# Projection quarters moved from turn 0 of a decoder layer to turns 1 and 2

## The chip, the cores and the metric

The kernel runs on one core of a Trainium2 chip: one launch, one program, the other cores idle. The metric is the time of the whole launch in microseconds of the device; several executions agree within 0.1%, and one execution more was taken with the hardware profiler.

## The reference, cut to what matters

One layer of a hybrid decoder trunk, for 1024 prompt positions and 64 sample positions (8 requests of 8), all in float32, width 1024:

```
xn = RMSNorm(h);  qa,ka,va,qb,kb,vb,ga,gb = split(xn @ w_in)      # 1024 -> 5120
yA = differential attention, 4 heads of 128, T5 bias, RMSNorm per head, @ w_proj_diff
yB = stick-breaking attention, 8 heads of 64,                           @ w_proj_sb
h  = h + (sigmoid(ga) * yA + sigmoid(gb) * yB) @ w_out
h  = h + PEER(RMSNorm(h));  y = RMSNorm(h)
```

PEER scores two sets of 128 keys in each of 8 heads, keeps the best 16 pairs of each head (128 experts a token), and adds gate * gelu(x . u_i) * v_i over them. u and v are tables of 16384 rows of 1024 numbers in HBM, and each token needs 128 rows of each. The projected k and v are outputs too.

## The kernel before, in words

Positions are cut into tiles of 128: eight prompt tiles, and a ninth of 64 sample rows. A first block ("prologue") normalizes all tiles, transposes them into `keyT` and `xT_end`, and projects tiles 0 and 1 with all of `w_in`. The projection of the other seven tiles is left over: it is cut into 70 units (a 512-column chunk c of `w_in` times a tile t), and each unit into four quarters. A quarter is two matmuls of K=128 into one PSUM bank, written in the trace as four records. Chunks come in the order 1, 2, 0, 4, 5, 3 with seven tiles each (28 quarters), then 6, 7, 8, 9 (the gates) for tile 2 alone, one unit each, then the same four chunks for the six other tiles.

The second block is one long list of beats. A turn has `BEATS` = 128 of them; turn t does for tile t, one after another:

- attention, beats 0 to 61 (`MERGE_AT` = 62): scores, exponentials, the stick-breaking scans of `z` and `rest`, transposes of the probabilities and products with v, in pieces laid on beats by hand (`at(beat, piece)`)
- merge, beats 62 to 84 (`KEYS_AT` = 85): 24 blocks of 512 KB of weights against the transposed rows (`branch_a`, `branch_b`, `out`, `query`), through a ring of four slots in `t_big` apart from a few kept blocks. A block is two 512-column matmuls
- routing, beats 85 to 127: VectorE's top-8, match and index operations, which end in the indices `t_idx`.

The experts of tile e are worked off during turn e+1: from beat 6 one u row per token and beat (`u_at`, gathered by GpSimd's indirect DMA, 512 KB, into `t_ring` of nine slots, and dotted by VectorE, `dve_dot`), and 24 beats later one v row per beat (`v_at`), added by VectorE (`dve_add`) or through a diagonal matmul on TensorE (`pe_add`). In turn 1, v rows are VectorE's alone up to beat 85. Turn 0 has no expert rows. An indirect DMA waits until the ring's slot from nine gathers earlier has been used.

Each engine runs its own in-order list, made from the same beats; nothing but semaphores binds the lists. On TensorE the order within a beat is `pe_add`, the pieces, then the quarters of that beat. ScalarE copies a finished unit from PSUM one beat after its fourth quarter (`act_quarter`, L1682) and stores it one beat later (`act_store`, L1689). When a quarter j ends its group, ScalarE also asks for quarter j of the next group's weights, 512 KB into the room that this quarter has just left (L1677), so the next group's first quarter waits for a transfer that starts three quarters before it:

```
pe.wait_ge(s_bw[j], 16 * (GROUP_OF[unit] + 1))
for k in range(2):
    m = nc.tensor.matmul(ps[0:height(t), bank_of(unit), :], xT_of(t, 2 * j + k, 2 * j + k + 1)[:, 0, :],
                         b_weights(j)[:, k, :], start=(j == 0 and k == 0), stop=(j == 3 and k == 1))
```

`quarter_beats` says on which beat each of the 280 quarters lies; `quarters` turns it round, and `beside_routing`, `bank_of`, `units_before` and `stored` are worked out from it. Users of a unit wait on its store: SyncE loads q, k, v and gates of tile t with `sp.wait_ge(*stored(c, t))` in `sync_attend`, and turn 3 onwards waits for all quarters.

Of the kernel before, what the change touches and what calls it, by code (L numbers as in the profile page):

```python
# [54 lines left out]
BEATS = 128  # L55
# [3 lines left out]
JOIN_0 = 2  # L59
MERGE_AT = 62  # L60
PE_GAPS = (65, 68, 74, 75, 81)
KEYS_AT = 85
# [38 lines left out]
def build(nc, a, o):  # L101
# [20 lines left out]
    with ctx:  # L122
# [479 lines left out]
        with ExitStack() as stage:  # L602
# [232 lines left out]


            NQ = 4 * len(B_UNITS)
            quarter_beats = [b for b in range(2, MERGE_AT, 2)] + [b for b in range(MERGE_AT, KEYS_AT, 3)] + [b for b in range(KEYS_AT, KEYS_AT + 26)]
            quarter_beats += [BEATS + b for b in range(MERGE_AT)] + [BEATS + b for b in range(MERGE_AT + 1, MERGE_AT + 20, 2)]
            quarter_beats += [BEATS + b for b in range(KEYS_AT, KEYS_AT + 40)]  # L840
            quarter_beats += sorted([2 * BEATS + b for b in range(JOIN_0 + 1, MERGE_AT)] + [2 * BEATS + b for b in (20, 30, 40)])
            quarter_beats += [2 * BEATS + b for b in range(MERGE_AT + 1, MERGE_AT + 20, 2)] + [2 * BEATS + b for b in range(KEYS_AT, KEYS_AT + 32)]
            assert len(quarter_beats) == NQ
            quarters = {}
# [80 lines left out]
            for u in range(HA):  # L925
                b = 5 + 4 * u
# [14 lines left out]
            for u in range(HA, 8):  # L941
                b = 21 + 9 * (u - HA)
# [1237 lines left out]
```

## Time and profile before

| | |
|---|---|
| median of 3 runs | 3631.15 us (3628.88 to 3632.02) |
| span of the profiled execution | 3780.3 us |
| projection quarters, in the span | 166 to 1108 us |
| turn 0: attention, merge, routing | 162.6 to 232.5, to 306, to 364 us |
| turn 1, first stretch (u rows alone) | 364 to 424 us |
| quarters in turn 0, 1, 2 | 64, 112, 104 |

A span of the profile is some 4% longer than a plain run. Rows name an engine (PE is TensorE, PEld its weight loads, DVE VectorE, ACT ScalarE, POOL GpSimd, SP SyncE), a line of the kernel and what is written from what. L1492 is the quarters' matmul, L1344 that of the merge, L1314 the scores, L1565 the exponential, L1576 and L1579 the sigmoids, L1775 VectorE's taking of scores. PE busy time is modelled and its records overlap a little; the chain of waits has a quarter at 1.72 us, its own records add up to 1.88.

### The profile page before, as it was taken

To read this page: it belongs to the slowest core of one execution; us is meant where nothing else is said; L and a number is where in the kernel's file an instruction comes from. 1 tells how busy PE (TensorE), PEld (TensorE's weight loads), DVE (VectorE), ACT (ScalarE), POOL (GpSimd) and SP (SyncE) were. 2 spreads that over 40 slices of the span, in tenths; PEclk is the share of its full clock that TensorE was granted. 3 is DMA by queue.
4 is the path that set the end of the run, shared out by engine and by line. 5 is a ranking of instruction groups with operands and counts; after the bars stand their busy time and mean duration, and the time that the engine had idled before them with its cause. 6 is when DMAs were issued, how large, how long until landed. Compare 5 with 4: busy or idle time off the path is not lost.

```text
span 3780.3 us, 28653 instructions
## 1 busy us (share of the span) xinstructions
PE 2881.4 (76%) x7810; PEld 1308.4 (35%) x7810; DVE 2661.7 (70%) x5556; ACT 923.6 (24%) x1844; POOL 2330.9 (62%) x2214
## 2 busy tenths in 40 slices
PE   7989879778886677777777777777687767876645
PEld 5644434333333332333233323432243323322211
DVE  4215878798787667687778677866687767667664
ACT  5322211121113211231123122422242214312100
POOL 0001666676666756676677666766777667666775
PEclk9999989899998899889988999889988989989878
DMA  7544999999999999999999999999999999999998
GB/s 240 183 143 164 368 419 418 413 401 418 414 396 362 382 412 371 353 376 414 364 356 373 396 375 356 361 397 381 363 329 392 387 375 389 347 390 348 372 371 318
DMA packets 404599, 1359.62 MB, mean 360 GB/s; under 512 B 47539, under 2 KB 51763, under 8 KB 403290
## 3 DMA queue, kind: packets, MB, share of 16 engines
q0 software_dynamic: 315616, 1148.34, 78.7%
q1 hardware_dynamic: 62162, 163.81, 11.6%
q10 hardware_dynamic: 26664, 45.64, 3.3%
q8 instruction: 65, 1.06, 0.1%
q14 instruction: 92, 0.75, 0.1%
HBM read 1329.82 MB, written 27.80 MB: 359 GB/s over the span
## 4 chain that ended last, share of the span: by engine, by line
PE 24%; POOL 19%; DMA 18%; issue 15%; DVE 12%; another core or an unknown queue 3%; ACT 3%; SPq 1%; DVEq 0%; ACTq 0%; POOLq 0%
POOL t_ring L1255 19%; DMA t_ring<-in_peer_v,t_idx 7%; PE ps L1344 7%; PE ps L1508 6%; PE ps L1492 6%; DMA t_ring<-in_peer_u,t_idx 6%; DVE t_ring L2060 5%; DVE t_acc L2081 3%; DMA t_big<-in_peer_w_query 2%; DMA t_big<-in_w_out 2%; PE ps L1283 1%; PE ps L1314 1%; DMA val<-in_w_in 1%; DMA keyT<-in_cache_k_sb 1%
## 5 line engine op out<-in xcount | busy, mean ns | idle before, releaser
L1508 PE MATMUL ps<-t_ring,t_diag 128*128 128x512 f32 (+1 forms) x2472 | 1314.0, 661 | 480.2 <-DMA t_ring<-in_peer_v,t_idx 379.4
L1255 POOL DMA_INDIRECT t_ring<-in_peer_u,t_idx x1088 | 1143.5, 1051 | 843.8 <-issue 304.1
L1255 POOL DMA_INDIRECT t_ring<-in_peer_v,t_idx x1088 | 1170.4, 1076 | 447.2 <-issue 292.4
L2060 DVE CUSTOM_DVE_ANT_0 t_ring<-t_ring,ps 128x1024 f32<-128x1024 f32 x960 | 1161.8, 1214 | 334.7 <-DMA t_ring<-in_peer_u,t_idx 274.9
L1508 PEld LDWEIGHTS ps<-t_ring,t_diag 128*128 128x128 f32 (+1 forms) x2472 | 459.2, 202 | 1214.6 <-DMA t_ring<-in_peer_v,t_idx 682.8
L2081 DVE SCALAR_TENSOR_TENSOR t_acc<-t_ring,t_wgt,t_acc 128x1024 f32<-128x1024 f32 x469 | 603.7, 1287 | 123.1 <-DMA t_ring<-in_peer_v,t_idx 102.2
L1492 PE MATMUL ps<-val,keyT 128*128 128x512 f32 x800 | 385.1, 617 | 46.7 <-DMA val<-in_w_in 34.8
L1344 PE MATMUL ps<-t_big,t_pTr 128*128 128x512 f32 x696 | 345.0, 641 | 59.4 <-DMA t_big<-in_w_out 20.1
L1700 ACT ACTIVATE t_diag<-ident,t_wgt 128x128 f32<-128x128 f32 x583 | 218.6, 397 | 534.5 <-PE ps L1508 251.4
L1535 ACT COPY t_pTr<-ps 128x512 f32<-128x512 f32 (+3 forms) x216 | 110.5, 512 | 597.2 <-PE ps L1283 389.1
L1492 PEld LDWEIGHTS ps<-val,keyT 128*128 128x128 f32 x800 | 150.7, 197 | 221.6 <-issue 182.5
L1344 PEld LDWEIGHTS ps<-t_big,t_pTr 128*128 128x128 f32 x696 | 135.9, 203 | 257.7 <-issue 146.8
L2060 DVE CUSTOM_DVE_ANT_0 t_ring<-t_ring,t_xn_sb 128x1024 f32<-128x1024 f32 x128 | 155.4, 1220 | 52.0 <-DMA t_ring<-in_peer_u,t_idx 46.0
L1283 PE MATMUL ps<-ident,t_big 128*128 128x128 f32 x576 | 102.2, 292 | 112.1 <-ACT t_pTr L1535 56.4
L1314 PE MATMUL ps<-keyT,t_big 128*128 128x512 f32 (+3 forms) x384 | 170.7, 559 | 9.8 <-ACT t_big L1579 7.0
L1327 PEld LDWEIGHTS ps<-val,t_pTr 128*128 128x128 f32 x864 | 127.1, 219 | 75.9 <-issue 62.8
L1492 PE MATMUL ps<-val,xT_end 128*128 128x512 f32 (+1 forms) x320 | 151.1, 607 | 0.0
L1327 PE MATMUL ps<-val,t_pTr 128*128 128x64 f32 (+1 forms) x864 | 128.1, 301 | 23.8 <-issue 13.9
L1283 PEld LDWEIGHTS ps<-ident,t_big 128*128 128x128 f32 x576 | 72.7, 151 | 192.8 <-issue 121.0
L1682 ACT COPY val<-ps 128x512 f32<-128x512 f32 (+1 forms) x70 | 40.8, 582 | 301.3 <-PE ps L1492 209.0
L1314 PEld LDWEIGHTS ps<-keyT,t_big 128*128 128x128 f32 x384 | 76.2, 215 | 86.0 <-issue 85.6
L1832 DVE TENSOR_TENSOR_SCAN t_big<-t_big 128x128 f32<-128x128 f32 (+7 forms) x64 | 86.7, 1354 | 14.8 <-ACT t_big L1576 13.0
(229 smaller groups left out, 2263.7 us busy)
## 6 DMA issues: line engine op xcount, KB each, us to landing
t_big<-in_peer_w_query SPq DMA_DIRECT2D x72, 512.0 KB
t_big<-in_w_out SPq DMA_DIRECT2D x65, 512.0 KB
val<-in_w_in ACTq DMA_DIRECT2D x52, 512.0 KB
wraw<-in_w_in SPq DMA_DIRECT2D x40, 512.0 KB, 5.6
t_ring<-in_peer_u,t_idx POOLq DMA_INDIRECT x1088
t_ring<-in_peer_v,t_idx POOLq DMA_INDIRECT x1088
t_big<-in_w_proj_sb SPq DMA_DIRECT2D x19, 512.0 KB
proj_d<-val ACTq DMA_DIRECT2D x36, 256.0 KB
```

The lines of the kernel that those rows point to most:

```text
L1255: pool.indirect_dma_start(row(kind, e, s), None, table, bass.IndirectOffsetOnAxis(ap=idx[:, e % 2, s:s + 1], axis=0)).then_inc(s_ring[g % ...
L1283: m = nc.tensor.transpose(ps[:, 6, k * P:k * P + n], blk, ident[0:n, 0:n])
L1314: m = nc.tensor.matmul(scores_of(t, hf)[:, c:c + wide], qz[:, u, hf, :], keyT[:, u, c:c + wide], start=True, stop=True)
L1327: m = nc.tensor.matmul(ps[:, 7, col:col + wide], pTr[:, kb, :], val[:, kb, u * P + hf * 64:u * P + hf * 64 + wide], start=(kb == 0), stop= ...
L1344: m = nc.tensor.matmul(ps[:, 2 + c, :], pTr[:, k, :], half, start=(k == blocks[0]), stop=(k == blocks[1] - 1))
L1492: m = nc.tensor.matmul(ps[0:height(t), bank_of(unit), :], xT_of(t, 2 * j + k, 2 * j + k + 1)[:, 0, :], b_weights(j)[:, k, :], start=(j == ...
L1508: m = nc.tensor.matmul(ps[0:n, c, :], diag[:, v_place[e, s] % NDG, 0:n], row("v", e, s)[:, c * CH:(c + 1) * CH], start=v_first(e, s), stop ...
L1535: act_T.raised_by(nc.scalar.copy(dst, src))
L1700: nc.scalar.activation(diag[:, k % NDG, 0:out_rows(e)], unit[:], ACT.Copy, scale=wgt[:, e % 2, s:s + 1]).then_inc(s_diag, 1)
L1832: nc.vector.tensor_tensor_scan(out=z[:, hf, kw - 1::-1], data0=rest[:, hf, kw - 1::-1], data1=rest[:, hf, kw - 1::-1], initial=1.0, op0=AL ...
L2060: nc.vector.tensor_tensor_reduce(out=row("u", e, s), in0=row("u", e, s), in1=x_row, scale=1.0, scalar=0.0, op0=ALU.mult, op1=ALU.add, accu ...
L2081: m = nc.vector.scalar_tensor_tensor(out=total, in0=row("v", e, s), scalar=wgt[:, e % 2, s:s + 1], in1=total, op0=ALU.mult, op1=ALU.add)
```

## The change

Only the list of beats is different. 280 quarters are done as before, in the same order.

```diff
-            quarter_beats = [b for b in range(2, MERGE_AT, 2)] + [b for b in range(MERGE_AT, KEYS_AT, 3)] + [b for b in range(KEYS_AT, KEYS_AT + 26)]
-            quarter_beats += [BEATS + b for b in range(MERGE_AT)] + [BEATS + b for b in range(MERGE_AT + 1, MERGE_AT + 20, 2)]
+            quarter_beats = [b for b in range(KEYS_AT, KEYS_AT + 28)]
+            quarter_beats += sorted([BEATS + b for b in range(MERGE_AT)] + [BEATS + b for b in range(2, MERGE_AT, 3)])
+            quarter_beats += [BEATS + b for b in range(MERGE_AT + 1, MERGE_AT + 20, 2)]
             quarter_beats += [BEATS + b for b in range(KEYS_AT, KEYS_AT + 40)]
-            quarter_beats += sorted([2 * BEATS + b for b in range(JOIN_0 + 1, MERGE_AT)] + [2 * BEATS + b for b in (20, 30, 40)])
+            quarter_beats += sorted([2 * BEATS + b for b in range(JOIN_0 + 1, MERGE_AT)] + [2 * BEATS + b for b in range(JOIN_0 + 3, MERGE_AT, 3)])
             quarter_beats += [2 * BEATS + b for b in range(MERGE_AT + 1, MERGE_AT + 20, 2)] + [2 * BEATS + b for b in range(KEYS_AT, KEYS_AT + 32)]
```

Counted out, quarters per stage:

| | before | after |
|---|---|---|
| turn 0: attention, merge, routing | 30, 8, 26 | 0, 0, 28 |
| turn 1: attention, merge, routing | 62, 10, 40 | 82, 10, 40 |
| turn 2: attention, merge, routing | 62, 10, 32 | 78, 10, 32 |

As the order is kept, units and switches of groups fall on other beats too: group 1 starts with beat 0 of turn 1 (before: beat 58 of turn 0), group 2 with beat 21 (beat 103 of turn 0), group 3 with beat 42 (20), group 4 with beat 67 (48), and the four groups of one unit and their successor with beats 9, 12, 15, 18 and 21 of turn 2 (before: 117 and 121 of turn 1, 3, 7 and 11 of turn 2).

## Rows read from the trace of the kernel before

**Rows 1.** The page: span, busy tenths in 40 slices, DMA issues.
```profile
span 3780.3 us, 28653 instructions
...
PE   7989879778886677777777777777687767876645
...
DMA  7544999999999999999999999999999999999998
...
val<-in_w_in ACTq DMA_DIRECT2D x52, 512.0 KB
...
proj_d<-val ACTq DMA_DIRECT2D x36, 256.0 KB
```

**Rows 2.** Windows of all engines: stretch, length, busy us, PEclk, DMA share, GB/s.
```profile
162.60:232.50 69.90, 65.72 (x204) 32.04 (x205) 15.25 (x66) 26.34 (x74) 0.00 (x0) 0.95 0.32 117
232.50:306.00 73.50, 64.55 (x169) 29.19 (x168) 6.40 (x7) 10.02 (x15) 0.00 (x0) 0.93 0.48 164
306.00:364.00 58.00, 56.91 (x152) 24.67 (x151) 39.81 (x215) 12.72 (x18) 8.55 (x9) 1.00 0.38 130
364.00:424.00 60.00, 58.53 (x171) 27.78 (x171) 49.26 (x111) 20.24 (x54) 30.49 (x31) 1.00 0.92 326
424.00:503.00 79.00, 63.65 (x170) 28.09 (x168) 68.12 (x96) 18.10 (x33) 57.00 (x54) 0.94 1.02 411
...
730.00:740.00 10.00, 2.99 (x4) 1.48 (x5) 7.93 (x11) 0.00 (x0) 4.89 (x6) 0.50 1.03 421
745.00:920.00 175.00, 137.60 (x366) 61.44 (x366) 154.33 (x250) 44.27 (x91) 122.71 (x111) 0.92 1.02 408
```

**Rows 3.** The chain of waits, 150 to 430 us: start, us, what.
```profile
171.86 1.72 PE ps L1492 x4
...
188.38 1.72 PE ps L1492 x4
...
220.18 5.93 DMA t_big<-proj_d
...
255.16 8.83 PE ps L1344 x16
...
265.71 6.88 PE ps L1344 x16
...
307.86 45.17 PE ps L1492 x104
...
358.62 5.15 PE ps L1492 x12
...
395.51 8.06 DMA val<-in_w_in
```

**Rows 4.** Waits of VectorE, 364 to 424 us: total, times, longest.
```profile
DVE t_big L1775 <- PE ps L1314: 12.2, 5, 7.8
```

**Rows 5.** Timeline of VectorE and ScalarE in turn 0: start, us, engine, line.
```profile
172.01 0.29 DVE L1775 CUSTOM_DVE_ANT_0 t_big<-ps,t_big 128x128 f32<-128x128 f32 x1 [9.11 <-PE ps L1314]
...
172.53 0.40 ACT L1565 ACTIVATE t_big<-t_big,t_nm 128x128 f32<-128x128 f32 x1 [4.99 <-DVE t_nm L1784]
...
199.74 0.28 ACT L1576 ACTIVATE t_big<-ps 128x128 f32<-128x128 f32 x1
...
208.42 0.28 ACT L1576 ACTIVATE t_big<-ps 128x128 f32<-128x128 f32 x1 [0.29 <-DVE ps L1788]
...
305.94 1.65 DVE L1884 MAX8 t_top<-t_big 128x8 f32<-128x128 f32 x8 [27.73 <-ACT t_big L1614]
...
356.26 0.29 DVE L1993 TENSOR_TENSOR t_gate<-t_gexp,t_grec 128x128 f32<-128x128 f32 x1
```

**Rows 6.** Windows of the quarters' matmuls alone (L1492).
```profile
424.00:503.00 79.00, 56.95 (x116) 21.35 (x116) 0.94 1.02 411
745.00:920.00 175.00, 116.15 (x228) 41.79 (x228) 0.92 1.02 408
```

**Rows 7.** Waits of all engines, 745 to 920 us: total, times, longest.
```profile
PE ps L1492 <- DMA val<-in_w_in: 23.5, 14, 3.0
```

## The prediction

> **What bounds the kernel now.** I first read the page's head and its 40 slices [rows 1], to see which stretches differ: up to slice 4 (378 us) TensorE is 7 to 9 tenths busy and the DMA engines 4 to 7; from slice 5 on the DMA engines are at 9 tenths everywhere. So there are two regimes. Then I cut the first 1,110 us, the only ones that hold projection quarters, into stages [rows 2]. Turn 0's attention (162.6 to 232.5 us) and merge (to 306) run with the DMA engines at 0.32 and 0.48; turn 0's routing (to 364) has TensorE busy 56.91 of 58.0 us; the start of turn 1, where only u rows are gathered, has it busy 58.53 of 60.0, with VectorE at 49.26. From 424 us on the DMA share is 1.02 at 408 to 411 GB/s. Third, the chain of waits through turns 0 and 1 [rows 3]: quarter follows quarter on it, 1.72 us each, and all of turn 0's routing is one piece of 45.17 us of quarters; it goes on into turn 1 (358.62 us), where VectorE waits 12.2 us for TensorE's scores, 7.8 of them before its very first one [rows 4]; its dot products stand behind those scores, and they free the ring for GpSimd's next gathers. So until about 424 us TensorE's in-order list sets the pace, and after it the DMA engines do, with VectorE close by.
>
> **Turn 0's attention: 30 quarters go.** That is 30 x 1.72 = 51.6 us of TensorE time [rows 3], but what is left is a chain between engines, and I rebuild it from the timeline [rows 5].
> (a) From the first scores to the table load that opens the stick heads (189.35 us). Per differential head there are two VectorE takes (0.29 + 0.08 + 0.15 each), two exponentials on ScalarE (0.40 + 0.19), a mapping of some 0.8, a transpose and its copy; walked in program order that is about 2.4 us a head instead of the 4.1 between eight quarters (171.86 and 188.38 us), and the first scores need not wait for two quarters (3.9 us). The load would start near 177.6: 11.7 us gained.
> (b) From there to the end of the next load (199.7 us): two table loads of 1.28 us, the four copies with scale and four squares, a third table load for the root. ScalarE is in line here, little goes: 0.7 us.
> (c) Stick heads, to the issue of the gates load (220.18 us): 8.7 us a unit now (199.74 to 208.42). Scores 0.4, mask 0.30, two sigmoids 0.55, scan 0.42, next mask 0.3, product 0.3, second half the same: about 3.5 us a unit. 20.5 us become 7.8: 12.7 gained.
> (d) The gates are asked for only after the last scores and take 5.93 us [rows 3]. Without weight loads beside them I take 4.9, so 1.0 gained; then 1.1 for the quarter ahead of the transposes.
> Sum 27.2 us. Bounds: 51.6 would need free hops; 20 would remain if (c) went at 5 us a unit.
> Against it stands the clock. TensorE would be busy about a third of that stretch (65.72 - 51.6 = 14 us of some 43); where the trace has it idle like that (730 to 740 us, 2.99 of 10 us busy) the granted clock is 0.50, the 1.2 GHz level [rows 2], and after a gap 16 records take 8.83 us against 6.88 warm [rows 3]. So I charge 3.5 us for slow small matmuls in the attention and 2.2 for a cold branch A. The Trainium skill (TensorE: Matmul & The Clock Gate, HAM oscillation) says that idle gaps send the clock to half rate and each burst pays again; the trace agrees at 255 us, but it also shows the rate back within a burst (8.83, not 13.7, for 16). By the page alone, with every product of attention and merge cold, the sum would lose some 40 us more; by the row it loses 5.7.
>
> **Turn 0's merge: 8 quarters go.** Only those inside a chain count. Beats 71 and 77 stand between products of equal kind [rows 3]: 1.72 each. Beats 62, 80 and 83 are half covered by ScalarE copies: 1.0 + 0.4 + 0.7. Beats 65, 68 and 74 lie under VectorE's mix and residual (1.24 us and more): nothing. 5.5 us, less 1.0 because the four-slot weight ring loses its padding: 4.5.
> Turn 0 up to its key scores: -27.2 + 3.5 + 2.2 - 4.5 = **-26 us** (bounds -16 and -34).
>
> **Given back at once, in routing and early turn 1.** VectorE's routing takes 50.6 us (305.94 to 356.55) [rows 5], and TensorE has 26 quarters there plus 5 of beats 0 to 4 of turn 1 before the first scores: it is already the later one [rows 4]. After: 28 + 6, so 3 x 1.72 = 5.2 us. The first group's 28 quarters now end exactly with routing, so its successor's weights are asked for only as quarters 24 to 27 end; an equal switch at 395.51 us took 8.06 us to land [rows 3], against 5.2 us until quarter 28 is due: +3, less 1.1 of present waiting for the routing. **+7 us** (4 to 10).
> Beats 5 to 29 of turn 1 get 9 more quarters. TensorE is at 97.5% there and everything waits behind it, so all of it counts: 9 x 1.72 = **+15.5 us**.
> At beat 30 of turn 1 the kernel is thus -26 + 7 + 15.5 = **-3.5 us** ahead. Most of the gain has moved, not vanished from the list.
>
> **The rest, where the DMA engines are full.** Counting quarters: beat 30 of turn 1 sees 94 done before, 68 after. The remaining time has to carry 26 quarters' more stores (6.5 x 0.262 = 1.7 MB) and one group switch more (4 x 0.524 = 2.1 MB). 3.8 MB at 412 GB/s = **+9.2 us** at a share of 1.02 [rows 1, 2]. In the old turn 0 this traffic ran at a share of 0.3 to 0.5 and cost nothing; that cover is gone.
> TensorE itself: rest of turn 1's attention, 29 quarters in 79.0 us [rows 6]: 29 x 1.72 + 6.7 for the rest (63.65 - 56.95) = 56.6; with 10 more 73.8, with its 4.7 us of waiting for quarter weights 78.5. It just fits, so any unevenness shows: +3 (0 to 10). Turn 2's attention: 57 x 1.72 + 21.5 = 119.5, with 16 more 147.0, plus 23.5 us of waits on weights [rows 7]: 170.5 of 175.0. Five switches of one-unit groups now fall into beats 9 to 21 instead of around the turn's edge. +4 (0 to 15). Where TensorE is late the DMA engines catch up on the 3.8 MB, so I take 3 off.
> SyncE's queue: its waits for stored q, k, v and gates of tile 2 are met later (unit 35 at beat 108 of turn 1 instead of 92, the gates' units near beat 21 of turn 2), still 20 and 30 beats before they are read. ScalarE's 280 / 4 = 70 copies and stores are the same in number. Nothing.
> **Sum:** -3.5 + 9.2 + 3 + 4 - 3 = +9.7, say **+10 us**. From turn 3 on the schedule is unchanged and passes a shift on whole. The profiled execution took 3780.3 us, the runs' median is 3631.15, 4% less; TensorE's part of the sum should be the same in both and the bytes' part a little smaller, so I carry the sum over unscaled: **3641 us**.
>
> **Rivals.**
> A, the gain stays (faster). TensorE's extra quarters in turns 1 and 2 find their place: other engines are then the later ones. For it: DMA share 0.92 in early turn 1, and TensorE idle 15.35 us of 79 and 37.4 of 175 later [rows 2]. Against it: 1.47 us idle of 60 in early turn 1. If half of the 15.5 is absorbed and the bytes cost half: -26 + 7 + 8 + 4.6 + 0 = -6; with turn 0 at its bound of -34, -14. It decides once turn 0 yields 8 us more than I took, or early turn 1 takes 8 less. 3617 us. The Trainium skill (Perfetto Trace Analysis, Optimization Strategy) advises interleaving regimes that lean on different engines, which is what would give this time; its condition, a free engine, is not met by the row at 364 us.
> B, a wash: turn 0 gives 26, the bytes slip into the moments when TensorE is late: -3.5 + 3 + 4 = +3.5. 3632 us.
> C, the one-unit groups hold TensorE. Each switch costs a landing of 8 us or more against 7 until the next quarter is due; if 5 of them stall everything by 4 us each in turn 2, +20 beyond the sum: 3661 us. For it: 14 such waits, up to 3.0 us, now [rows 7]; against it: VectorE and the ring ride over them, the DMA share stays at 1.02.
> D, turn 0's clock falls and stays down, merge included, so that turn 0 gives only about 10: 3657 us.
>
> **Chances.** The forecast with its bounds (3634 to 3652) 0.50; A 0.15; B 0.20; C 0.09; D 0.06. Within 0.2%, about what a measurement of this kernel can tell, is 7.3 us (3623.9 to 3638.4): B, the low end of the forecast and the weak end of A: 0.29. Faster 0.13, slower 0.58. Range 3617 to 3659: A's 3617 to C's lower part.
>
> **What would show it.** VectorE's first top-8 of turn 0 near 280, not 305.94; a granted clock of 0.5 to 0.7 over turn 0's attention; the first scores of turn 1 only 19 us earlier than now; beat 30 of turn 1 only 3 or 4 earlier; all beats of turn 3 about 10 us later. It is wrong if TensorE is no longer over 95% busy in the first beats of turn 1, or if turn 0 up to its routing shrinks by less than 16 or more than 34 us.

## The result and the profile after

The changed kernel takes 3654.35 us (median of 6 runs, 3644.69 to 3661.58), the kernel before 3631.59 us beside it: ratio 1.0066, 95% interval 1.0049 to 1.0082, some 24 us slower. The direction and the whole range (3617 to 3659 us) held; the size was forecast at 10 us and is more than twice that, just outside the forecast's own bounds (3634 to 3652).

The first trace of the kernel before, which the prediction rests on, turned out to be of an odd execution. A second one of the same kernel has a span of 3626.7 us, like its plain runs. The two agree within some 5 us up to the start of turn 3 and part only after it: turns 3 to 7 are longer by 6 to 8% each in the first (turn 3 takes 389.9 us there and 363.9 in the second), turn 8 by 0.8%. So the rows used above hold, but not the sentence that a profiled span is 4% longer than a run. From here on the second trace is the base.

The page of the changed kernel: span, slices, DMA share.

```profile
span 3651.2 us, 28653 instructions
...
PE   7879988969897777777778777887788777877746
...
DMA  7543899999999999999999999999999999999998
```

Against [rows 1] TensorE's early slices look alike; the DMA row begins its nines a slice later: it has an 8 where the kernel before has its first 9. For stages one has to go to windows. First the kernel before (second trace): turn 0 up to its first top-8, routing up to the first dot product, then dot products 6 to 30 and 30 to 62 of turn 1, 6 to 30 and 30 to 62 of turn 2, counted in beats. The columns are those of [rows 2].

```profile
162.60:304.50 141.90, 128.88 (x371) 60.82 (x372) 21.58 (x72) 36.39 (x89) 0.00 (x0) 0.95 0.41 143
304.50:363.50 59.00, 57.91 (x155) 25.05 (x155) 40.41 (x219) 12.82 (x18) 8.56 (x9) 1.00 0.39 136
363.50:415.30 51.80, 47.98 (x132) 21.59 (x131) 37.03 (x88) 14.60 (x43) 21.58 (x23) 0.97 0.84 293
415.30:514.80 99.50, 85.49 (x229) 38.53 (x228) 84.94 (x123) 23.90 (x45) 68.60 (x64) 0.95 1.01 402
753.00:827.70 74.70, 58.09 (x165) 27.12 (x166) 68.07 (x127) 19.21 (x48) 52.31 (x46) 0.98 1.03 410
827.70:931.50 103.80, 79.75 (x215) 35.17 (x214) 88.63 (x125) 25.27 (x42) 73.17 (x65) 0.92 1.03 414
```

The same six stages of the changed kernel:

```profile
162.60:279.60 117.00, 80.59 (x217) 42.73 (x216) 21.15 (x71) 31.01 (x80) 0.00 (x0) 0.70 0.39 135
279.60:351.90 72.30, 68.35 (x165) 30.07 (x166) 40.42 (x219) 12.83 (x19) 8.55 (x9) 0.91 0.33 122
351.90:409.60 57.70, 57.33 (x159) 26.73 (x158) 37.17 (x90) 15.93 (x45) 21.57 (x23) 1.00 0.79 259
409.60:514.60 105.00, 97.34 (x269) 43.70 (x268) 85.24 (x123) 25.30 (x47) 71.30 (x65) 1.00 0.99 392
745.40:843.30 97.90, 70.97 (x180) 30.32 (x178) 68.99 (x128) 21.00 (x50) 54.56 (x50) 0.95 0.98 384
843.30:950.20 106.90, 91.97 (x253) 41.51 (x253) 88.85 (x124) 25.00 (x42) 73.80 (x65) 0.95 1.03 410
```

Read side by side: turn 0 up to routing is 24.9 us shorter; routing is 13.3 longer; early turn 1 is 5.9 longer and the rest of its attention 5.5. Then comes the line that matters: beats 6 to 30 of turn 2 take 97.9 us instead of 74.7, with the DMA share down from 1.03 to 0.98 and TensorE idle for 27 us. That stretch must be read with the one ahead of it. ScalarE asks for 20 of the 512 KB weight blocks in it, against 5 in the kernel before; between beat 86 of turn 1 and beat 6 of turn 2 it is 4 against 19. In the earlier stretch the changed kernel gains 11.1 us, in the later one it loses 23.2: 12.1 over both.

The chain of waits of the changed kernel through turn 0's merge, its routing and the start of turn 1. L1345 is the merge's matmul, L1493 the quarters' (one line further down than before).

```profile
207.05 8.81 PE ps L1345 x16
...
217.23 7.15 PE ps L1345 x16
...
230.15 16.07 PE ps L1345 x32
...
255.48 17.05 PE ps L1345 x32
...
281.75 46.88 PE ps L1493 x104
328.65 10.68 DMA val<-in_w_in
339.38 3.78 PE ps L1493 x4
```

All quarters are gone from attention and merge, and routing is still one piece of quarters, 46.88 us against 45.17 [rows 3]. Behind it stands something new: 10.68 us until a weight transfer of the second group has landed, and then a quarter at half rate, 3.78 us: after two waits of 3.9 us together for these landings TensorE's granted clock was 0.50 (339.0 to 343.2 us).

TensorE's waits in beats 6 to 30 of turn 2, the changed kernel and then the kernel before (total, times, longest):

```profile
PE ps L1493 <- DMA val<-in_w_in: 26.9, 17, 3.0
```

```profile
PE ps L1492 <- DMA val<-in_w_in: 11.2, 7, 3.0
```

The landings themselves, the 24 weight transfers between 640 and 860 us of the changed kernel:

```profile
DMA to landing us min/median/max: 7.9/12.6/15.4
```

The same transfers of the kernel before take as long there (7.9/12.0/15.3 us), so a landing isn't slower for being in the changed kernel. In turn 0 it is: the four that open a group at 332.6 us of the kernel before land in 4.0 to 5.0 us, the four at 326.9 us of the changed one, beside the first gathers, in 8.7 to 12.3.

### The profile page after: what moved, and what is told of

The parts are those of the page before. It is cut to its first block, busy times and chain, and to the rows that moved or that the text cites. A ratio compares the mean times of both kernels' runs of the same rounds, so it can differ in the third digit from the quotient of the medians.

```text
span 3651.2 us, 28653 instructions
## 1 busy us (share of the span) xinstructions
PE 2864.7 (78%) x7810; PEld 1307.6 (36%) x7810; DVE 2665.4 (73%) x5556; ACT 929.4 (25%) x1844; POOL 2317.1 (63%) x2214
## 3 DMA queue, kind: packets, MB, share of 16 engines
q0 software_dynamic: 315616, 1148.34, 79.8%
## 4 chain that ended last, share of the span: by engine, by line
PE 28%; POOL 25%; DMA 22%; issue 11%; DVE 7%; ACT 2%; SPq 0%; DVEq 0%; ACTq 0%; POOLq 0%
POOL t_ring L1256 25%; DMA t_ring<-in_peer_v,t_idx 11%; PE ps L1493 10%; PE ps L1345 8%; PE ps L1509 6%; DMA val<-in_w_in 4%; DMA t_ring<-in_peer_u,t_idx 3%; DVE t_ring L2061 2%; DMA t_big<-in_peer_w_query 2%; DMA t_big<-in_w_out 2%; PE ps L1284 2%; DVE t_acc L2082 1%; PE ps L1315 1%; ACT t_pTr L1536 1%; DMA keyT<-in_cache_k_sb 1%
## 5 line engine op out<-in xcount | busy, mean ns | idle before, releaser
L1509 PE MATMUL ps<-t_ring,t_diag 128*128 128x512 f32 (+1 forms) x2472 | 1295.6, 652 | 436.1 <-DMA t_ring<-in_peer_v,t_idx 408.2
L1256 POOL DMA_INDIRECT t_ring<-in_peer_v,t_idx x1088 | 1156.2, 1063 | 429.8 <-issue 277.0
L1509 PEld LDWEIGHTS ps<-t_ring,t_diag 128*128 128x128 f32 (+1 forms) x2472 | 450.2, 199 | 1156.7 <-DMA t_ring<-in_peer_v,t_idx 736.0
L1493 PE MATMUL ps<-val,keyT 128*128 128x512 f32 x800 | 380.5, 615 | 55.1 <-DMA val<-in_w_in 55.1
L1345 PE MATMUL ps<-t_big,t_pTr 128*128 128x512 f32 x696 | 343.1, 639 | 58.3 <-DMA t_big<-in_peer_w_query 19.7
L1493 PEld LDWEIGHTS ps<-val,keyT 128*128 128x128 f32 x800 | 150.6, 195 | 239.7 <-issue 178.2
L1345 PEld LDWEIGHTS ps<-t_big,t_pTr 128*128 128x128 f32 x696 | 135.2, 202 | 255.2 <-issue 147.2
L1493 PE MATMUL ps<-val,xT_end 128*128 128x512 f32 (+1 forms) x320 | 148.7, 606 | 7.7 <-issue 7.7
L1315 PEld LDWEIGHTS ps<-keyT,t_big 128*128 128x128 f32 x384 | 77.3, 222 | 77.9 <-issue 74.1
```

Of the source, the lines that this page charges most:

```text
L1256: pool.indirect_dma_start(row(kind, e, s), None, table, bass.IndirectOffsetOnAxis(ap=idx[:, e % 2, s:s + 1], axis=0)).then_inc(s_ring[g % ...
L1315: m = nc.tensor.matmul(scores_of(t, hf)[:, c:c + wide], qz[:, u, hf, :], keyT[:, u, c:c + wide], start=True, stop=True)
L1345: m = nc.tensor.matmul(ps[:, 2 + c, :], pTr[:, k, :], half, start=(k == blocks[0]), stop=(k == blocks[1] - 1))
L1509: m = nc.tensor.matmul(ps[0:n, c, :], diag[:, v_place[e, s] % NDG, 0:n], row("v", e, s)[:, c * CH:(c + 1) * CH], start=v_first(e, s), stop ...
```

## The experiments

All times are ratios to the kernel before, run beside them on the same chip (its median was 3624 to 3627 us there). The changed kernel was not run beside them, so what is said against it compares two ratios. To see where a difference arises I also took from each trace the start of VectorE's first top-8 and of the dot products of certain beats ("2.30" is beat 30 of turn 2). The table has them as us earlier (-) or later than in the second trace of the kernel before.

```
             before   after  turn2  turn1  added  no gate  no gate  turn 0  filled  turn 2  turn 1  filled,
                             late   late   narrow loads    loads    narrow  holes   as bef. as bef. 9 whole
                                                  (after)  (before)
 top-8        304.5   -24.9  -24.8  -23.2  -24.0  -25.2    +1.5    -13.3    -0.1    -9.2    -7.4    -2.5
 1.6          363.5   -11.6  -11.1  -12.7  -13.1  -12.0    +1.5    -13.3    -4.8    -4.8    -2.1    -7.2
 1.22         394.0    -3.7   -3.2  -13.7  -11.6   -4.1    +1.5    -13.3    -9.9    +6.8    +1.2   -12.3
 1.30         415.3    -5.8   -4.5  -16.8  -11.1   -5.7    -2.1    -15.9   -15.1    +3.5    -5.6   -17.5
 1.86         599.8    +3.5   +3.6   +5.1   -5.1   +3.3    -2.3    -16.3   -15.3   +16.1    -2.5   -16.3
 2.6          753.0    -7.6  -10.2   -9.8  -19.0   -7.2   -13.6    -17.0   -15.7   +15.6   -14.9   -16.8
 2.30         827.7   +15.6   +2.7  +13.5   +3.5   -8.8   -19.3    -16.1   -14.9   +16.4    +6.2   -19.6
 2.86        1013.8   +19.4  +25.8  +17.9   +6.2   -6.2   -16.0    -15.3   -14.4   +17.7    +9.8   -18.1
 3.6         1154.4   +18.8  +27.2  +21.7   +8.5   -5.9   -13.2    -12.8   -12.7   +19.1   +11.4   -18.5
 ratio        1.000  1.0066 1.0098 1.0044 1.0006 0.9999   0.996   0.9972   0.997  1.0025  1.0033  0.9961
```

Behind turn 3 nothing differs between the kernels, yet single traces drift by 5 us and more either way, which is why the ratios, and not the last line of a trace, give the verdicts.

**The kernel before again.** No edit.

> The kernel before once more, unchanged, for a trace of it beside those of the other kernels: ratio 1.000 within 0.002. Its profiled span should be near 3630 us rather than 3780, if the first trace was of an execution with slower memory; all stages up to beat 6 of turn 1 (364.9 us in the first trace) should stand where they were, because TensorE sets their pace.

1.0002 (0.9982 to 1.0023). Span 3626.7 us. The first dot product is at 363.5 us, 1.4 earlier than in the first trace. As expected. Its ten times lie between 3619.3 and 3643.5 us, a wider spread than that of the three runs before.

**Turn 2's doubled beats late.**

```diff
-... [2 * BEATS + b for b in range(JOIN_0 + 3, MERGE_AT, 3)])
+... [2 * BEATS + b for b in range(25, MERGE_AT, 2)])
```

> The changed kernel, with turn 2's 19 doubled beats at 25, 27, ... 61 instead of 5, 8, ... 59, so that the switches of the one-unit groups lie four beats apart and not three. Theory 1 (the bunched switches hold TensorE, because a switch takes its weights' landing of 12 to 15 us): 8 to 15 us faster than the changed kernel, 3639 to 3646 us. Theory 2 (TensorE or the DMA engines are simply full over the turn as a whole): no difference, 3651 to 3657 us.

1.0098 (1.0070 to 1.0127): not faster but, if anything, slower than the changed kernel (the intervals overlap, so theory 2's "no difference" isn't excluded; theory 1's gain is). The trace has two halves. Beats 6 to 30, with the switches four beats apart, take 87.6 us instead of 97.9, the 10 us of theory 1. But beats 30 to 86 then take 23 us more than in the kernel before, against 4 in the changed one. Here are its two stretches:

```profile
900.00:920.00 20.00, 20.00 (x58) 9.74 (x57) 17.03 (x24) 5.48 (x10) 12.28 (x11) 1.00 0.78 284
960.00:980.00 20.00, 19.19 (x47) 8.68 (x48) 9.33 (x11) 1.25 (x3) 5.72 (x5) 1.00 0.62 237
```

In the first, among the doubled beats, TensorE is busy from end to end and the DMA engines are not: it falls behind the gathers. The second lies in the merge, and most of the loss is there: 6.8 us up to beat 62 and 16.3 from 62 to 86. Just ahead of the merge TensorE waited four times, 11.6 us in all, for the weights of the switch at beat 58. The merge's first transposes start at 958.86 us, 17.9 behind the dot product of beat 62; in the changed kernel it is 1.0. So the changed layout was near TensorE's limit in turn 2, as the prediction had it (170.5 of 175 us), and quarters pushed into that turn's second half go over it.

**Turn 1's doubled beats late.**

```diff
-... [BEATS + b for b in range(2, MERGE_AT, 3)])
+... [BEATS + b for b in range(22, MERGE_AT, 2)])
```

> The changed kernel, with turn 1's 20 doubled beats at 22, 24, ... 60 instead of 2, 5, ... 59. Theory 1 (TensorE's list alone sets the pace of turn 1's first beats, while later ones have room): beat 22 of turn 1 is reached 11 to 12 us earlier (7 quarters of 1.72) and 3 to 8 us of that are left at the end: 3646 to 3651 us. Theory 2 (turn 1's attention is full of TensorE work from end to end, so that it doesn't matter where the quarters lie): all is given back by beat 62, 3652 to 3657 us.

1.0044 (1.0027 to 1.0062), 8 us faster than the changed kernel by the ratios, though the intervals overlap. Beats 6 to 22 of turn 1, this kernel first, then the changed one:

```profile
350.80:380.30 29.50, 29.50 (x88) 15.14 (x87) 24.59 (x62) 6.27 (x20) 14.04 (x15) 1.00 0.83 273
```

```profile
351.90:390.30 38.40, 38.40 (x106) 18.01 (x104) 24.66 (x64) 7.37 (x21) 14.04 (x15) 1.00 0.73 236
```

TensorE is busy for every microsecond of both; VectorE's work is the same 24.6 us. Six quarters fewer are 8.9 us: TensorE's list alone is the pace there. In this trace all of it is given back by beat 86 (+5.1 against +3.5), which is theory 2; the ratio speaks for theory 1. The traced execution was the slowest of the twelve (3654.05 us against a median of 3646.23). What is kept at the end stays open between 0 and 8 us.

**The added quarters made narrow.**

```diff
+ADDED = [n for n in range(1, NQ) if quarter_beats[n] == quarter_beats[n - 1]]
...
+wide = 64 if n in ADDED else CH
-m = nc.tensor.matmul(ps[0:height(t), bank_of(unit), :], ...
+m = nc.tensor.matmul(ps[0:height(t), bank_of(unit), 0:wide], ...
```

> The changed kernel, with the 39 quarters that are second on a doubled beat of turns 1 and 2 cut to 64 of 512 columns (part of the projection is left out): all transfers, switches and waits stay, most of their TensorE time goes. Theory 1 (of the loss, 15 us and a few more are TensorE's time in turn 1, about 9 are bytes, the rest waiting for weights, which stays): 15 to 22 us faster than the changed kernel, about 3634 us. Theory 2 (bytes and waits for weights make nearly all of it): 5 us or less faster, 3649 us or more. Theory 3 (TensorE's time makes all of it): 35 us or more faster, 3619 us or less.

1.0006 (0.9988 to 1.0024): 22 us faster than the changed kernel by the ratios, 10.5 by the traces (the traced execution was the slowest of the twelve). Theory 1, by the ratios. The table tells where: 11.4 us are gained up to beat 6 of turn 2, and then nothing between its beats 6 and 30, where this kernel loses 22.5 us as the changed one loses 23.2. TensorE's wait for weights there is 28.3 us in 13 waits. So turn 1's loss is in good part TensorE's time, and turn 2's first loss is not. Behind beat 30 of turn 1 the narrow quarters are worth 6.1 us up to beat 6 of turn 2 and 8.0 up to its beat 62. At a granted clock of 1.00 a quarter cut to 64 columns took 0.55 us in this kernel, against 1.88 for a whole one, so some TensorE time of the added quarters is still there.

**Four switches without their loads**, in the changed kernel and in the one before:

```diff
+NOT_LOADED = (7, 8, 9, 10)
...
+if g + 1 not in NOT_LOADED:
     act.wait_ge(s_bq, n + 1)
     act.dma_start(b_weights(j), b_source(B_GROUPS[g + 1][0], j)).then_inc(s_bw[j], 16)
...
-pe.wait_ge(s_bw[j], 16 * (GROUP_OF[unit] + 1))
+pe.wait_ge(s_bw[j], 16 * sum(g not in NOT_LOADED for g in range(GROUP_OF[unit] + 1)))
```

> The changed kernel without the weight loads of the switches to groups 7, 8, 9 and 10 (the one-unit groups of chunks 7, 8, 9 multiply with the weights of chunk 6, so the gates of tile 2 are wrong in part; chunk 6's second group uses what is there): 16 transfers of 512 KB less, 8.4 MB. Theory 1 (in turn 2's beats 6 to 30 the changed kernel loses to the bytes of these switches and to TensorE's waits for their landing, which also empty the DMA engines for a while): 28 to 34 us faster than the changed kernel, so 0 to 10 us faster than before, and beats 6 to 30 of turn 2 take 65 to 72 us, not 98. Theory 2 (bytes only, 8.4 MB at 0.415 MB a us): 20 us faster, 4 us slower than before.

> The kernel before with the same four switches' loads left out (8.4 MB). In it two of the switches lie at the end of turn 1 and three at the start of turn 2, four beats apart. Theory 1 (bytes, and few stalls of the DMA engines, since their share stays at 1.03 there): 18 to 22 us faster than before. Theory 2 (each switch stalls here as much as in the changed kernel): 28 us or more faster.

The changed kernel goes from 1.0066 to 0.9999 (0.9980 to 1.0018), the kernel before from 1 to 0.9960 (0.9938 to 0.9982): 24 us and 14.5 us for the same 8.4 MB. By bytes at 0.415 MB a us it would be 20. The first lies between its two theories (28 to 34, and 20), the second below both of its own. Beats 6 to 30 of turn 2 in the changed kernel without the loads:

```profile
745.80:818.90 73.10, 66.90 (x191) 30.95 (x192) 67.85 (x127) 21.93 (x52) 56.45 (x50) 1.00 1.01 405
```

73.1 us instead of 97.9, with all doubled quarters in place. That settles what these 23 us are: the loads of the switches (four of the five here), and not TensorE's time. Most of it is their bytes: the stretch carries 15 weight blocks more than in the kernel before, 7.9 MB, or 19 us at 0.415 MB a us, and the kernel before pays for them in the stretch ahead of it.

What the place of the switches costs beyond the bytes lies between two readings. 24 us less 20 for the bytes is 4; 24 less the 14.5 that the kernel before gains is 10, with intervals that leave it at -2 to 22. The second is likely too high. Without its loads the kernel before meets the next bound: in the same beats, 69.0 us long, VectorE is busy for 67.5 and the DMA engines move 374 GB/s, so it can't gain the whole of the bytes.

**Turn 0's quarters made narrow, nothing moved** (the same edit as above, for n < 36, on the kernel before).

> The kernel before with its first 36 quarters, those of turn 0's attention and merge but two, cut to 64 of 512 columns (part of the projection is left out); nothing is moved, all waits and transfers stay. It shows what an empty turn 0 is worth where nothing is given back. Theory 1 (a quarter's TensorE time is on the path in the attention, and the gain passes to the end whole): the first top-8 some 24 us earlier and 20 to 25 us faster than before. Theory 2 (the gain of turn 0 is swallowed later in any case, as the DMA engines are full from turn 1 on): under 8 us faster.

0.9972 (0.9953 to 0.9992), 10 us; 14.0 in the trace. That is half of what theory 1 expected, and the first top-8 comes 13.3 us earlier, not 24. The rows show what held it back, at least in part: the clock. In the kernel before it is granted 0.94 from 170 to 180 us and 1.00 from there to 270; here it stays at 0.50 from 162 to 220 us, even while TensorE is busy with narrow quarters from end to end:

```profile
190.00:200.00 10.00, 10.00 (x50) 9.98 (x49) 3.76 (x12) 4.77 (x14) 0.00 (x0) 0.50 0.14 55
```

```profile
180.38 0.95 PE L1494 MATMUL ps<-val,keyT 128*128 128x64 f32 x4
```

A narrow quarter thus took 0.95 us here, against 1.88 us for a whole one at the full clock and 0.55 for a narrow one at it. So the run doesn't show what an empty turn 0 is worth with the clock up. What it does show is the second part of theory 1: the 13.3 us gained up to the first top-8 are still 12.8 at beat 6 of turn 3. A gain of turn 0 is not swallowed by full DMA engines; it passes to the end.

**Half of the change each.**

```diff
 # turn 2 as before, against the kernel before
+quarter_beats = [b for b in range(2, 34, 2)] + [b for b in range(KEYS_AT, KEYS_AT + 28)]
+quarter_beats += sorted([BEATS + b for b in range(MERGE_AT)] + [BEATS + b for b in range(2, MERGE_AT, 3)])
...
 # turn 1 as before, against the changed kernel
+quarter_beats = [b for b in range(2, 42, 2)] + [b for b in range(KEYS_AT, KEYS_AT + 28)]
+quarter_beats += [BEATS + b for b in range(MERGE_AT)] + [BEATS + b for b in range(MERGE_AT + 1, MERGE_AT + 20, 2)]
...
```

> One half of the change: turn 1 has the 82 quarters in its attention of the changed kernel, turn 2 its 62 of before, and the 16 that are over stay in turn 0's attention, at beats 2 to 32; routing of turn 0 has 28. The one-unit switches lie where they lay before. Theory 1 (most of the loss comes from the five switches in beats 9 to 21 of turn 2, which are gone here): within 4 us of the kernel before, and beats 6 to 30 of turn 2 take 73 to 77 us, not 98. Theory 2 (each half loses in proportion): 10 to 14 us slower than before.

> The other half: turn 2 has the 78 quarters of the changed kernel with the five switches in beats 9 to 21, turn 1 its 62 of before, and the 20 that are over stay in turn 0's attention, at beats 2 to 40; routing of turn 0 has 28. Theory 1 (turn 2's switches cost 17 us of moved bytes, which turn 1 saves in part, and 9 of stall): beats 6 to 30 of turn 2 take 95 to 100 us and the whole is 5 to 12 us slower than before. Theory 2 (turn 1's extra quarters were the loss): within 3 us of the kernel before, or faster.

1.0025 (1.0003 to 1.0046) and 1.0033 (1.0012 to 1.0053): 9 and 12 us, together about the loss of the whole. The first is a miss of theory 1, which gave that half at most 4 us; it is nearer to theory 2, a loss in proportion. Its turn 2 did what was expected, 75.5 us for beats 6 to 30:

```profile
768.60:844.10 75.50, 59.58 (x165) 27.78 (x166) 68.14 (x127) 19.20 (x48) 52.60 (x48) 0.95 1.02 403
```

but turn 0 gave only 9.2 us for 22 quarters fewer, and turn 1's 20 extra ones took 20.9 between its beats 6 and 86. Here too the granted clock fell, to 0.82 over turn 0 up to the first top-8, against 0.95. The eight quarters taken from the merge bought nothing: it takes 78.7 us from the gates' sigmoid to the top-8, against 77.9 in the kernel before (79.5 in the other half, where 18 quarters fewer gave 7.4 us). The second is as theory 1 had it, with 95.8 us in beats 6 to 30 of turn 2:

```profile
738.10:833.90 95.80, 71.17 (x177) 30.48 (x177) 68.87 (x127) 20.00 (x50) 53.08 (x49) 0.93 1.00 392
```

**A layout from the readings: the holes filled.**

```diff
+quarter_beats = sorted([b for b in range(2, MERGE_AT, 2)] + [29]) + sorted([b for b in range(MERGE_AT, KEYS_AT, 3)] + [74, 75]) + [b for b in range(KEYS_AT, KEYS_AT + 24)]
+quarter_beats += [BEATS + b for b in range(MERGE_AT) if b not in (7, 12, 17, 22, 27)] + sorted([BEATS + b for b in range(MERGE_AT + 1, MERGE_AT + 20, 2)] + [BEATS + b for b in (64, 68, 74, 78)])
```

> A layout drawn from the readings, from the kernel before: turn 0 gets three quarters where TensorE idles behind ScalarE or VectorE (beats 29, 74, 75) and has 24 in its routing instead of 26; turn 1's attention leaves out beats 7, 12, 17, 22 and 27, and its merge takes four more (64, 68, 74, 78); all from turn 1's routing on is as before. Theory 1 (TensorE's list alone sets the pace from routing of turn 0 to beat 26 of turn 1, and the merges have room): first dot product 3 to 4 us earlier, beat 30 of turn 1 8 to 11 us earlier, 5 to 9 us faster at the end, 0.15 to 0.25%. Theory 2 (the DMA engines take it back, being full from beat 30 on): the same time within 3 us.

0.9970 (0.9950 to 0.9990), 11 us faster than the kernel before, somewhat more than theory 1 expected. Its beats 6 to 30 of turn 1:

```profile
358.70:400.20 41.50, 38.75 (x114) 17.85 (x113) 36.43 (x87) 14.89 (x44) 23.03 (x25) 1.00 1.02 404
```

41.5 us instead of 51.8, for 5 quarters fewer, and the DMA share has gone from 0.84 to 1.02: the gathers now run as fast there as anywhere. Turn 0 has three quarters more and reaches its first top-8 0.1 us earlier. The quarter in its attention costs 3.0 us up to the gates' sigmoid (0.6 in the trace of the next layout, which has it too), and the two in its merge pay for it. From the gates' sigmoid to the first top-8, the kernel before (second trace, eight quarters), this one (ten) and the changed kernel (none):

```profile
226.60:304.50 77.90, 67.94 (x187) 31.21 (x187) 6.35 (x6) 13.74 (x20) 0.00 (x0) 0.96 0.54 180
```

```profile
229.60:304.40 74.80, 68.16 (x193) 31.25 (x193) 6.35 (x6) 13.62 (x20) 0.00 (x0) 1.00 0.54 183
```

```profile
200.00:279.65 79.65, 59.56 (x146) 27.60 (x146) 6.34 (x6) 12.07 (x17) 0.00 (x0) 0.80 0.43 147
```

Two quarters more make the stretch 3.1 us shorter. Where the kernel before has TensorE idle for 3.97 us ahead of the transposes at 277.05 us, this one does quarters; its clock stays at 1.00, four transposes take 0.66 us instead of 1.11, and the next eight records of `query` 3.70 instead of 5.27.

**One switch less**: chunk 9 whole behind 6, 7 and 8 of tile 2, on that layout and on the kernel before.

```diff
-B_GROUPS += [(c, B_TILES[:1]) for c in (6, 7, 8, 9)] + [(c, B_TILES[1:]) for c in (6, 7, 8, 9)]
+B_GROUPS += [(c, B_TILES[:1]) for c in (6, 7, 8)] + [(9, B_TILES)] + [(c, B_TILES[1:]) for c in (6, 7, 8)]
```

> The layout with the filled holes, and besides the order of groups changed so that chunk 9 is done for all seven tiles in one group (6, 7, 8 for tile 2, then 9 whole, then 6, 7, 8 for the rest): one switch and 2.1 MB of weights less. By the price of a switch in the kernel before (14.5 us for four): 3 to 5 us faster than the layout with the filled holes, so 13 to 17 us faster than before. If the switches cost nothing where TensorE has room: the same as that layout, 11 us faster than before.

> The kernel before with that order of groups alone: one switch less. 3 to 5 us faster than before (0.1%) by the price of a switch; 0 if the switches cost nothing here.

0.9961 (0.9944 to 0.9977) and 0.9978 (0.9962 to 0.9994): 14 and 8 us faster than the kernel before. The first is as expected, the second is above the 3 to 5 us, which its interval (2 to 14 us) still holds. The first has the lowest ratio here of the kernels that do the whole work, though over the filled holes alone its gain lies within the intervals. From the gates' sigmoid to the first top-8 it takes 74.8 us with ten quarters, as the filled holes do.

## Why the prediction was right, and where its sizes were off

**What bounds the kernel.** Right. TensorE's list sets the pace up to beat 26 or so of turn 1: six quarters taken out of beats 5 to 20 shorten that stretch by 8.9 us, and five out of beats 7 to 27 by 10.3. The two signs of being wrong that were named didn't appear: TensorE is busy for 57.33 of 57.70 us in beats 6 to 30 of turn 1, and turn 0 up to its routing shrank by 24.9.

**Turn 0's attention, -27.2 and 3.5 for the clock.** The walk held almost to the microsecond. The first table load was put at 177.6 us, and parts (a) to (d) put the gates' sigmoid at 200.0; ScalarE's rows of the changed kernel:

```profile
176.80 1.28 ACT L1577 ACT_TABLE_LOAD   x1 [0.99 <-DVE t_big L1804]
...
199.99 1.91 ACT L1602 ACTIVATE t_big<-t_big 128x2048 f32<-128x2048 f32 x1 [3.81 <-DMA t_big<-proj_d]
```

In the first trace of the kernel before that sigmoid started at 226.13 us: 26.1 gained. The clock did fall,

```profile
162.00:204.00 42.00, 22.85 (x79) 16.41 (x78) 14.80 (x65) 21.60 (x66) 0.00 (x0) 0.50 0.38 135
```

0.50 over the whole attention. The 3.5 us charged for it don't show beside the walk; whether the chain hardly felt it or the walk was that much too slow, no run here tells.

**Turn 0's merge, -4.5 and 2.2 for a cold start.** This is the step whose sign was wrong: a gain of 2.3 us was forecast, and there was none. From the gates' sigmoid to the first top-8 the four traces with eight quarters in the merge take 77.8 to 79.8 us, the seven with none 78.6 to 80.3 (the changed kernel 79.7), and the two with ten 74.8. Branch A takes 8.81 us for 16 records, as expected, but the groups of four transposes are at 1.13 us instead of 0.66 as well, and the 32 records each of `out` and `query` at 16.07 and 17.05; those of `out` took 15.71 (8.83 + 6.88) with a quarter between them. The quarters had stood in part in waits, where they cost little and kept TensorE's granted clock up: two more of them make the stretch shorter, as the filled holes show. This is rival D in small; against the forecast it cost 2 to 4 us, not 16. The Trainium skill (TensorE: Matmul & The Clock Gate, HAM oscillation) has the rule that idle gaps send the clock to half rate and that each burst pays again. The rows agree in kind (0.80 over this stretch against 0.96), but not with the estimate of some 40 us that was drawn from the page.

**Given back at once, +7.** Measured 13.3. The 3 quarters are there; the switch was mis-sized: 10.68 us of landing and not 8.06, and the quarter behind it at half rate. The landing that I took came from a stretch at a DMA share of 0.92; here nine gathers are started at once.

**Beats 5 to 29, +15.5.** Measured +5.8 by the second trace, 10.2 against the first; the two traces of the kernel before differ by 4.4 us in this stretch alone. Beats 6 to 22 lost 7.9. In beats 22 to 30 both kernels have a switch (group 3 from beat 20 before, group 2 from beat 21 after), and TensorE waits 0.4 us for the changed one's weights and 3.0 for the other's. At beat 30 the sum had -3.5; -5.8 was measured. That it came so close is luck in part: one term is 6 us too small, the other 5 to 10 too large.

**The rest, +9.2, +3, +4 and -3.** This is the step that failed in size: 13 forecast, 24.6 measured up to turn 3. Three terms share it, and the runs size two of them.

- The bytes (9.2): no run isolates them. Behind beat 62 of turn 2 both kernels have the same transfers left, and they stay 18.7 to 18.8 us apart.
- TensorE's time behind beat 30 of turn 1 (3, and part of the 4): the added quarters made narrow give 5 to 8 us there, and they keep part of their time. With 20 quarters more in turn 1 alone, its beats 6 to 86 take 20.9 us more.
- The five switches in beats 9 to 21 of turn 2 (the rest of the 4, less 3; as rival C at 20 more): 4 to 10 us beyond their bytes.

The mechanism of the third is C's. A switch takes 12.6 us to land when the engines are full, against the 6.3 to 6.9 us at which its quarter is due (measured between the same quarters without the loads). TensorE then stands for 26.9 us in all, against 11.2. Up to 830 us the DMA engines stay full all the same, at a share of 1.03; they run dry only at the end of the bunch, once TensorE works off what was late:

```profile
830.00:840.00 10.00, 10.00 (x34) 5.09 (x34) 8.14 (x12) 5.81 (x19) 5.06 (x4) 1.00 0.63 217
```

217 GB/s where 415 are had: 4.8 us of transfer time lost in this one window. "VectorE and the ring ride over them, the DMA share stays at 1.02" was right for most of the stretch and wrong for its end. It was also taken from a kernel whose switches stood four beats apart.

What stays open: 5 us of the 24 that appear in the traces only behind turn 3, where nothing was changed and traces of one kernel differ as much.

## What to carry to other kernels

Work moved out of an engine-bound stretch is a gain only if the next stretch has another bound from its first beat. Here the same in-order list bound the kernel for 60 us more, so that most of the gain moved with the work; three quarters added to turn 0 and seven taken from its routing and the attention behind it made the kernel 11 us faster, where emptying turn 0 of thirty-eight made it slower. Filler work in waits can be worth more than its own time, since it can keep the clock up. And before prefetched transfers are pushed closer together, price the landing at the load of their new place, not of their old one.

## What the runs showed of the hardware that had not been expected

- A transfer of 512 KB on ScalarE's queue lands in 4.0 to 5.0 us in turn 0's routing of the kernel before, without gathers beside it, in 8.7 to 12.3 beside the first nine gathers of the changed one, and in 7.9 to 15.4 (median 12.6) around the start of turn 2.
- TensorE busy for 22.85 of 42 us with small matmuls was granted 0.50 throughout, the 1.2 GHz level; the dense products behind it lost by it. With narrow quarters between them TensorE was busy for 10.00 of 10 us and still granted 0.50. Two quarters more in the merge kept the clock at 1.00 and made it 3.1 us shorter.
- Matmuls cut from 512 to 64 columns cost 0.29 of whole ones, not an eighth: 0.55 us for a quarter's four records against 1.88 at a granted clock of 1.00. At 0.50 it was 0.95 against 3.78.
- Two executions of one kernel can agree within 5 us up to turn 3 and then differ by 6 to 8% in each of five turns, as the two traces of the kernel before do (3780.3 and 3626.7 us in all).
